# An eight-core decoder layer: other sums of squares and w_ada slots ahead of the V stage, and another order of work between the output projection and the first expert ids

**Profiler page.** How to read it: one execution, slowest core, us unless ns; L and a number is a source line. 1 busy time by engine, 2 the same in 40 slices (tenths; PEclk the granted TensorE clock), 3 DMA queues, 4 the chain that set the end, 5 groups by cost and what they waited for, 6 DMA issues and landing times.

```text
span 417.5 us, 3773 instructions; the slowest of 8 cores (407.3 to 417.5 us)
## 1 busy us (share of the span) xinstructions
PE 303.3 (73%) x1316; PEld 185.5 (44%) x1316; DVE 254.1 (61%) x588; ACT 94.8 (23%) x198; POOL 83.1 (20%) x116
## 2 busy tenths in 40 slices
PE   4599979999999799998799393553624455344744
PEld 2448858867888677635785171110201111010210
DVE  1399596457786669734725694488444965444453
ACT  5342313453333525312210110030000200000002
POOL 3021010101023111000452223331413313223000
PEclk9758878898999989988955798765866856668778
DMA  7999999997899973898299999999999999999981
GB/s 204 318 277 340 291 355 324 283 334 223 293 299 255 303 249 124 279 299 306 89 287 331 339 334 345 332 345 340 341 329 334 338 344 331 348 339 343 338 306 29
DMA packets 18146, 123.36 MB, mean 295 GB/s; under 512 B 2542, under 2 KB 2798, under 8 KB 4432
## 3 DMA queue, kind: packets, MB, share of 16 engines
q0 software_dynamic: 13072, 90.55, 65.2%
q1 hardware_dynamic: 4400, 31.90, 24.1%
q10 hardware_dynamic: 656, 0.69, 0.7%
HBM read 122.84 MB, written 0.29 MB: 295 GB/s over the span
## 4 chain that ended last, share of the span: by engine, by line
DMA 39%; PE 34%; DVE 14%; issue 5%; ACT 4%; POOL 3%; POOLq 0%; DVEq 0%; ACTq 0%
DMA uv_rows<-in_peer_uv,ids 35%; PE ps L1005 5%; PE ps L1007 5%; PE ps L1006 5%; DMA a_raw<-in_w_ada 4%; DVE uv_rows L966 3%; PE ps L1287 3%; PE ps L1114 2%; POOL uv_rows L437 2%; PE ps L1088 2%; PE ps L1124 2%; DVE a_raw L674 2%; PE ps L1197 2%; PE ps L1134 2%; PE ps L1146 1%
## 5 line engine op out<-in xcount | busy, mean ns | idle before, releaser
L1287 PE MATMUL ps<-uv_rows,diag 128*64 128x512 f32 x256 | 91.4, 879 | 87.7 <-DVE diag L978 87.7
L966 DVE CUSTOM_DVE_ANT_0 uv_rows<-uv_rows,ps 128x1024 f32<-128x1024 f32 x64 | 77.4, 1221 | 83.2 <-DMA uv_rows<-in_peer_uv,ids 83.1
L437 POOL DMA_INDIRECT uv_rows<-in_peer_uv,ids x64 | 60.2, 940 | 165.8 <-PE ps L1287 112.4
L1287 PEld LDWEIGHTS ps<-uv_rows,diag 128*64 128x64 f32 x256 | 24.4, 199 | 152.4 <-DVE diag L978 102.7
L674 DVE CUSTOM_DVE_ANT_0 a_raw<-a_raw,silu_row 128x1024 f32<-128x1024 f32 x48 | 57.0, 1220 | 4.5 <-DMA a_raw<-in_w_ada 4.5
L617 ACT ACTIVATE act_sb<-dots 128x4 f32<-128x4 f32 (+2 forms) x19 | 3.9, 205 | 169.0 <-DVE dots L966 169.0
L691 DVE TENSOR_TENSOR w_lo<-w_raw,w_hi 128x1024 fp32r<-128x1024 f32 x16 | 19.5, 1221 | 21.4 <-ACT w_hi L476 21.3
L1247 PEld LDWEIGHTS ps<-h,w_pq 128*128 128x128 f32 x192 | 28.2, 239 | 1.6 <-issue 1.6
L393 POOL DMA_DIRECT2D a_raw<-in_w_ada x16 | 8.8, 549 | 100.1 <-DVE mod_sum L674 100.1
L1247 PE MATMUL ps<-h,w_pq 128*128 128x64 f32 x192 | 28.4, 324 | 0.0
L1005 PE MATMUL ps<-ht_hi,w_hi 128*128 128x512 f32 x64 | 26.3, 411 | 0.0
(11 more groups left out here) (241 smaller groups left out, 395.9 us busy)
## 6 DMA issues: line engine op xcount, KB each, us to landing
a_raw<-in_w_ada POOLq DMA_DIRECT2D x16, 1024.0 KB, 9.0
a_raw<-in_w_ada SPq DMA_DIRECT2D x8, 1024.0 KB, 16.1
w_raw<-in_w_kq SPq DMA_DIRECT2D x8, 1024.0 KB, 11.9
w_pq<-in_w_pq SPq DMA_DIRECT2D x4, 2048.0 KB, 15.2
wo_sb<-in_w_o POOLq DMA_DIRECT2D x4, 1024.0 KB, 14.6
w_raw<-in_w_v SPq DMA_DIRECT2D x3, 1024.0 KB, 17.5
xt<-in_xt_in SPq DMA_DIRECT2D x4, 576.0 KB, 7.7
w_raw<-in_w_v SPq DMA_DIRECT2D x2, 512.0 KB, 14.9
```

What stands on the lines that cost most here:

```text
L437: pool.indirect_dma_start(uv_rows[:, n % UV_SLOTS, :], None, peer_uv, bass.IndirectOffsetOnAxis(ap=ids[:, n:n + 1], axis=0)).then_inc(uv_l ...
L966: V.tensor_tensor_reduce(uv_rows[:, slot, 0:D], uv_rows[:, slot, 0:D], ps[:, 5:7, :].rearrange("p a n -> p (a n)"), 1.0, 0.0, ALU.mult, AL ...
L1287: done = mm(ps[half * OWN:(half + 1) * OWN, 0, :], diag[:, g % DIAGS, e, :], uv_rows[:, slot, D + half * HALF:D + (half + 1) * HALF], star ...
```

**Timings so far.**

| | before |
|---|---|
| median of 3 runs | 416.46 us (416.35 to 416.63) |
| profiled execution, its own time | 419.31 us |
| span of its slowest core (core 6) | 417.5 us |
| spans of the cores | 407.3 to 417.5 us |
| TensorE busy in the span | 303.3 us (73%) |
| VectorE busy | 254.1 us (61%) |
| DMA | 123.36 MB, mean 295 GB/s |
| chain that ended last: DMA, TensorE, VectorE | 39%, 34%, 14% |
| of it, gathers into uv_rows | 35% |

**Reference program.**

```python
mod = silu(c) @ w_ada + b_ada                       # 1024 -> 6 * 1024, in float32
sh1, sc1, gt1, sh2, sc2, gt2 = split(mod)
h = rmsnorm(x, g_pre_mix) * (1 + sc1) + sh1         # x: 512 tokens x 1024
y = hybrid_mixer(h)     # input projection, 4 differential and 8 forgetting heads, output projection
x = x + gt1 * rmsnorm(y, g_post_mix)
h = rmsnorm(x, g_pre_ffn) * (1 + sc2) + sh2
q = (h @ w_pq).reshape(512, 8, 2, 128)              # 8 heads, two halves of a query
s = einsum('thpd,pnd->thpn', q, sub_keys)           # 128 keys for each half
sv, si = top_k(s, 16)
cand = sv[..., 0, :, None] + sv[..., 1, None, :]    # 16 x 16 sums
top_s, pos = top_k(cand, 16)                        # 16 experts of 16384 for each token and head
ids, g = expert_of(si, pos), softmax(top_s)
out = einsum('thkd,thk->td', peer_v[ids], g * gelu(einsum('thkd,td->thk', peer_u[ids], h)))
x = x + gt2 * rmsnorm(out, g_post_ffn)
```

**Change tried.** Before the V stage VectorE adds up all eight squares, and TensorE takes the column sums of one tile; the bias matmuls and their copies come earlier, and the matmuls that fill TensorE's waits are other ones. The first eight w_ada loads use five slots, two of them in v_sb. In the attention units VectorE has three w_ada tiles in each; the other eight are spread over the stretch from the output projection to the choice of experts, the last two behind the ids of choice 0. The fifth modulation vector (the gate of the second sub-layer) and what is made of it come later. The ids of choice 0 come in two parts, the first eight from the 8x8 sums of the best eight of each half. Three output projections stand ahead of the last turning of probabilities, and the shift matmuls are divided otherwise. The load of w_pq[0] has an earlier wait. The diff, cut:

```diff
 A_SLOTS, W_SLOTS, SPLIT_SLOTS, UV_SLOTS, SQ_SLOTS = 3, 3, 2, 11, 4
 ADA_UNITS = 24
-LATER_TILES = [4, 3, 3, 4, 4, 4, 5, 5]
+MODS_AFTER = {2: 2, 5: 3}
+GATE2_GROUP = 2
 ADA1 = 8
-DVE_SUMMED = 6
+ADA1_SLOTS = 5
 V_SPLITS = KD
 LAST_BANKS = [2, 0, 1, 3, 4, 5, 6, 7]
...
+            sb("ht_lo_home", [P, KD, T], F32, s)
             w_pq0 = sb("w_pq0", [P, KD, 4, P], F32, s)
...
         rstd_diag = sb("rstd_diag", [OWN, OWN])
-        shift_spread = sb("shift_spread", [P, KD, OWN])
+        shift_spread = h_own
         query = sb("query", [P, 2, 4 * OWN])
         top_v = sb("top_v", [P, 2, TOPK])
...
+        def ada_slot(a):
+
+            if a < ADA1:
+                slot = a % ADA1_SLOTS
+                if slot >= A_SLOTS:
+                    return v_sb[:, 2 * (slot - A_SLOTS):2 * (slot - A_SLOTS) + 2, :].rearrange("p a d -> p (a d)")
+            else:
+                slot = (a - ADA1) % A_SLOTS
+            return a_raw[:, slot, :]
+
         block = ctx.enter_context(nc.Block())
         forget = slice(FOX_HEADS)
...
             def load_ada(a):
-                if a >= A_SLOTS:
-                    sp.wait_ge(ada_step, 2 * (a - A_SLOTS + 1))
-                sp.dma_start(a_raw[:, a % A_SLOTS, :], w_ada[a]).then_inc(a_loaded[a % A_SLOTS], 16)
+                if a >= ADA1_SLOTS:
+                    sp.wait_ge(ada_step, 2 * (a - ADA1_SLOTS + 1))
+                sp.dma_start(ada_slot(a), w_ada[a]).then_inc(a_loaded[a % ADA1_SLOTS], 16)
...
+            sp.wait_ge(lo_done, V_SPLITS + UNITS - 1)
+            sp.wait_ge(q_rows_mm, UNITS - 1)
+            sp.dma_start(w_pq_sb[0][:, :, :, :], w_pq[0]).then_inc(pq_loaded[0], 16)
             sp.wait_ge(split_used, V_SPLITS + UNITS)
-            for j in range(2):
-                sp.dma_start(w_pq_sb[j][:, :, :, :], w_pq[j]).then_inc(pq_loaded[j], 16)
+            sp.dma_start(w_pq_sb[1][:, :, :, :], w_pq[1]).then_inc(pq_loaded[1], 16)
             sp.wait_ge(ada_step, 2 * ADA_UNITS)
             sp.dma_start(w_pq_sb[2][:, :, :, :], w_pq[2]).then_inc(pq_loaded[2], 16)
...
-                    act.wait_ge(sq_used, k - SQ_SLOTS + 1 if k < SQ_SLOTS + 2 else k - SQ_SLOTS - 1)
+                    act.wait_ge(sq_used, 1 if k < SQ_SLOTS + 2 else k - SQ_SLOTS)
                 act.activation(sq[:, k % SQ_SLOTS, :], xt[:, k, :], ACT.Square).then_inc(sq_ready, 1)
-                if k == 1:
+                if k == 3:
...
+            act.activation(bias_row[:, 0:HALF], ps[0:N_DIFF, 5, :], ACT.Copy)
+            act.activation(bias_row[:, HALF:BIAS_LEN], ps[0:N_DIFF, 6, 0:BIAS_LEN - HALF], ACT.Copy).then_inc(bias_row_ready, 1)
...
+            query_copy(0)
             act.wait_ge(h2_ready, 1)
             act.activation(h2[:, :, 1, :], h2[:, :, 0, :], ACT.Copy).then_inc(h2_twice, 1)
...
-            act.wait_ge(gate2_mm, 1)
-            act.activation(gate2[:, :], ps[:, 3, :], ACT.Copy).then_inc(gate2_ready, 1)
             for g, size in enumerate(GROUPS):
                 at = slice(group_first[g], group_first[g] + size)
                 act.wait_ge(u_used, group_first[g] + size)
                 act.activation(act_sb[:, at], dots[:, at], ACT.Gelu_apprx_tanh).then_inc(gelu_done, 1)
+                if g == GATE2_GROUP - 1:
+                    act.wait_ge(mod_ready, 4)
+                    for k in range(KD):
+                        done = act.activation(gate2_spread[:, k, :], ident[:, :], ACT.Copy, scale=mod[:, 5, k:k + 1])
...
+            dve.wait_ge(sq_ready, 2)
+            V.tensor_tensor(sq_sum[:, 1, :], sq[:, 0, :], sq[:, 1, :], ALU.add).then_inc(sq_used, 1)
+            for k in range(2, KD):
                 dve.wait_ge(sq_ready, k + 1)
-                if k >= 4:
-                    dve.wait_ge(sq_used, k - 3)
-                last_sum = sq[:, k - 2, :] if k < 4 else sq_sum[:, k % 2, :]
-                V.tensor_tensor(sq_sum[:, k % 2, :], last_sum, sq[:, k % SQ_SLOTS, :], ALU.add).then_inc(sq_used, 1)
-            dve.wait_ge(sq_used, DVE_SUMMED - 2)
-            V.tensor_tensor(sq_sum[:, 0, :], sq_sum[:, 0, :], sq_sum[:, 1, :], ALU.add).then_inc(sq_used, 1)
+                dve.wait_ge(sq_used, k - 1)
+                V.tensor_tensor(sq_sum[:, k % 2, :], sq_sum[:, (k + 1) % 2, :], sq[:, k % SQ_SLOTS, :], ALU.add).then_inc(sq_used, 1)
             ada_n = [0]
...
                 if u >= 1:
                     spread_sums(u - 1)
+                if u > N_DIFF:
+                    forget_bias(u - N_DIFF)
                 ada_tile()
+                if u == 7:
+                    dve.wait_ge(q_rows_mm, UNITS)
+                    dve.wait_ge(mod_ready, 2)
+                    V.tensor_copy(shift_spread[:, :, :], mod[:, 3, :].unsqueeze(2).to_broadcast([P, KD, OWN])).then_inc(shift_ready, 1)
                 ada_tile()
                 if u >= 1:
...
                 if u == 2:
                     query_sums()
-                if u >= N_DIFF:
-                    forget_bias(u - N_DIFF)
-                if u + 1 < UNITS:
-                    for n in range(LATER_TILES[u] - 3):
-                        ada_tile()
-                if u in (2, 4, 6):
-                    mod_out(u // 2 + 1)
+                if u == N_DIFF:
+                    forget_bias(0)
+                if u in MODS_AFTER:
+                    mod_out(MODS_AFTER[u])
             row_max(UNITS - 1)
             spread_sums(UNITS - 1)
             probs_out(UNITS - 1)
...
-            dve.wait_ge(mod_ready, 3)
-            V.tensor_copy(shift_spread[:, :, :], by_dim(3)).then_inc(shift_ready, 1)
-            for n in range(LATER_TILES[UNITS - 1] - 3):
-                ada_tile()
-            mod_out(5)
+            mod_out(4)
+            ada_tile()
+            ada_tile()
             dve.wait_ge(y_sum_mm, 1)
...
+            ada_tile()
             dve.wait_ge(x1_turned, 1)
+            dve.wait_ge(mod_ready, 3)
             V.tensor_tensor(h2_pre[:, :, :].rearrange("p (h b) t -> p b h t", h=2), ps[:, 4, :].rearrange("p (b h t) -> p b h t", h=2, t=OWN),
                             mod[:, 4, :].rearrange("p (h b) -> p b h", h=2).unsqueeze(3).to_broadcast([P, KD // 2, 2, OWN]), ALU.mult).then_inc(x1_scaled, 1)
...
+            ada_tile()
...
             def apart():
...
+                square = [P, EARLY, EARLY]
+                dve.wait_ge(key_scores, 1)
+                for p in range(2):
+                    steps.count(V.max(top_v[:, p, 0:8], s(p)))
+                steps.wait()
+                apart()
+                for p in range(2):
+                    steps.count(V.max_index(top_i[:, p, 0:8], top_v[:, p, 0:8], s(p)))
+                steps.count(V.tensor_tensor(early_cand[:, :, :], top_v[:, 0, 0:8].unsqueeze(2).to_broadcast(square),
+                                            top_v[:, 1, 0:8].unsqueeze(1).to_broadcast(square), ALU.add))
+                steps.wait()
+                steps.count(V.tensor_copy(top_f[:, :, 0:8], top_i[:, :, 0:8]))
+                steps.after(V.max(best[:, 0:8], flat(early_cand)))
+                apart()
+                steps.after(V.max_index(pos[:, 0, 0:8], best[:, 0:8], flat(early_cand)))
+                decode(0, 0, EARLY, EARLY)
+                apart()
+                steps.count(V.match_replace(flat(early_left), best[:, 0:8], flat(early_cand), REMOVED))
+                for p in range(2):
+                    steps.count(V.match_replace(left[:, p, :], top_v[:, p, 0:8], s(p), REMOVED))
+                steps.wait()
+                apart()
+                for p in range(2):
+                    steps.count(V.max(top_v[:, p, 8:16], left[:, p, :]))
+                steps.wait()
+                apart()
+                for p in range(2):
+                    steps.count(V.max_index(top_i[:, p, 8:16], top_v[:, p, 8:16], left[:, p, :]))
+                steps.wait()
+                V.tensor_copy(top_f[:, :, 8:16], top_i[:, :, 8:16]).then_inc(level1_done, 1)
+
+            def later_ids():
+
+                flat = lambda tile: tile[:, :, :].rearrange("p a b -> p (a b)")
...
+                steps.after(V.tensor_tensor(cand[:, :, :], top_v[:, 0, :].unsqueeze(2).to_broadcast(square),
+                                            top_v[:, 1, :].unsqueeze(1).to_broadcast(square), ALU.add))
+                steps.after(V.tensor_copy(cand[:, 0:EARLY, 0:EARLY], early_left[:, :, :]))
+                steps.after(V.max(best[:, 8:16], flat(cand)))
+                apart()
+                V.tensor_scalar(neg_best[:, 0:1], best[:, 0:1], -1.0, None, ALU.mult).then_inc(best_ready, 1)
+                steps.after(V.max_index(pos[:, 0, 8:16], best[:, 8:16], flat(cand)))
+                dve.wait_ge(level1_done, 1)
+                decode(0, EARLY, TOPK, TOPK)
+
             def level2(j):
                 flat = lambda tile: tile[:, :, :].rearrange("p a b -> p (a b)")
-                if j >= 1:
...
                 steps.after(V.max(best[:, 0:8], flat(cand)))
                 apart()
```

(147 more changed lines are left out.)

6 lines of the change are left out of this document (removed).

**Estimate beforehand.** It took the DMA engines to bound the kernel from the first gather on: gather start plus bytes after it. 416.5 - 9.4 + 12.4 = 419.5 us; it predicted 419.2 us, 8 times in 10 between 414.8 and 423.0.

**Outcome.** Slower: a run takes 3.9% more time than it did.

| | before | changed |
|---|---|---|
| median | 416.54 us (416.35 to 416.66) | 432.65 us (431.94 to 433.41) |
| ratio, 95% interval | 1 | 1.0388 (1.0367 to 1.0408) |
| profiled execution, its own time | 419.31 us | 432.23 us |
| span of its slowest core | 417.5 us (core 6) | 430.4 us (core 7) |
| mean over the 8 cores: first query matmul of the attention units (V stage over) | 81.6 us | 85.3 us |

The last five rows are worked out from the traces of all eight cores of each profiled execution. The kernel is 16.1 us slower by the medians. The profiled execution of the kernel before was 2.8 us over its median, so the traces show 12.9 us of it (419.31 against 432.23); the other 3.2 us stand in no trace. Of the 12.6 us of mean span, 11.5 lie behind the first gather. The gathers themselves begin no sooner.

What follows compares the result with a forecast made beforehand.

Steps and rivals of the forecast that it cites:

- the give-back: After the first gather: loads of w_pq[2] and w_pq[3], 4.2 MB, fall into the full DMA stretch, costing 12.4 us at 338 GB/s.
- What bounds the end: From the first gather on: DMA engines are the limit, 0.99 busy at 338 GB/s; time is gather start plus bytes after it.
- So the gathers start about 9 us sooner.: Ahead of the first gather: gains in the V stage and the tail together bring the gathers about 9 us sooner.
- 5 us for the V stage: V stage as a whole: fewer column sums, earlier bias matmuls and five slots counted as a gain of 5 us.
- the 3 us forecast: Start of the V stage: with the bias matmuls gone from in front of the first V matmuls, it begins about 3 us sooner.
- The chain's piece of 18.02 us for a w_ada load: V stage: a later break for a w_ada tile issued at 33.26, where DMA engines are full; five slots only reorder it.
- The rival outcome: V stage gives about 9 us by an earlier clock rise and no w_ada wait, ending at 415.5 us; faster: chance 0.25.
- The tail, about 4 us in three terms: Tail before the gathers: shift matmuls in gaps 0.5 us, query copy ahead of h2 copy 0.6, early ids about 2.8.
- its main term: Sorting before the first gather: the 8x8 early ids save about 2.8 us of 6.5 us.
- Its four gains, 5, 0.5, 0.6 and 2.8 us: Ahead of the gathers: V stage 5 us, shift matmuls in gaps 0.5, query copy ahead of h2 copy 0.6, early ids 2.8.
- the sum, 419.5: Whole kernel: 416.5 us less 9.4 gained ahead of the gathers plus 12.4 given back makes 419.5 us.

**Why the prediction missed: right about the give-back, wrong about the gain.**

It forecast 419.2 us, slower, between 414.8 and 423.0. The kernel took 432.65 us, where the kernel before took 416.54. Two kernels are compared below by the means over the eight cores unless a core is named. On another chip the changed kernel took 1.032 times what the kernel before took there; the runs that put a part of the change back are read against that.

- **What bounds the end.** The prediction said that from the first gather on, the DMA engines set the time, so the end is the start of the gathers plus the bytes behind it. Right in the main: over 140 us of that stretch the slowest core moved 338 GB/s before and 339 after. Four traces with the same 71.65 MB in the stretch took 223.1 to 225.9 us for it, so here the rule holds to within 3 us.
- **The main cause of the loss.** The last w_ada tiles went behind the expert ids of choice 0, and the loads of w_pq[2] and w_pq[3], 4.2 MB, wait for the last tile. They went from a stretch where the DMA engines had room into the full one. The prediction put 12.4 us on this; the stretch grew by 11.5 us, and its bytes from 67.44 to 71.65 MB. With all w_ada tiles back in their old places the bytes were 67.46 MB again, the stretch shrank from 223.1 to 211.0 us and the time by 13.6 us, to 0.999 of the kernel before. With only w_pq[3] moved out of the stretch (69.55 MB) the time fell by 7.4 us.
- **The step that failed: "So the gathers start about 9 us sooner."** They started at 200.6 us, 199.5 before. On another chip it was 198.3.
- **Its largest term, 5 us for the V stage, was the wrong one.** The stage's first matmul did come 2.7 us sooner, near the 3 us forecast, but the stage ended 3.7 us later (85.3 against 81.6 us), because TensorE then waited 8.2 us in it instead of 2.7. On another chip it waited 8.4 us; the stage ended at 82.1 there, at a granted clock of 0.97 instead of 0.86 from 50 us on. The DMA engines were full from 20 to 60 us in both kernels, and on core 7 moved 12.7 MB before and 12.5 after. In the changed kernel VectorE, and behind it TensorE, waited for the fourth w_ada load, which landed at 43.0 us instead of 35.8. An earlier start of the arithmetic brings no bytes sooner: the sixth w_ada load landed at 51.2 us before and 51.6 after. The prediction named that the engines were full there and counted the gain all the same. With three slots instead of five the ratio was 1.0327 against 1.0317, so the slots gave nothing.
- **How much there was to gain.** The chain's piece of 18.02 us for a w_ada load is the time from issue to landing and not time lost. TensorE's waits in the whole stage were 2.3 us on that core and 2.7 us in the mean, so a start 2.7 us sooner and no wait at all would have given 5.4 us. The rival outcome, 415.5 us by a stage that gives 9 us, would have needed a faster clock besides; the clock from 50 us on was 0.83 before and 0.86 after, and the waits grew.
- **What made the fourth w_ada load late.** The early bias matmuls let the bias table's 1 MB load start 10 us sooner, from another queue, ahead of w_v and w_ada loads that were needed first: on core 7 one w_v load landed at 37.5 us instead of 31.0, in the mean at 37.1 instead of 32.0. With the bias table's load held back to its old time it landed at 33.8 and the fourth w_ada load at 37.5, but then the wait was for the sixth, which landed at 52.6, and TensorE still waited 7.2 us in the stage. The kernel took 3.2 us less (1.0241), by its slowest core; in the profiled executions the mean span was no shorter. So this load is a small part of the loss. The Trainium skill, page "DMA: Bandwidth & Descriptors", section "Queues, rings and completion order", says that each DMA engine takes turns, packet by packet, between the queue rows that have work. By that rule a load from GpSimd's queue passes loads that wait in SyncE's; the landing times of the w_v load on core 7 agree (31.0, 37.5, and 33.9 with the load held back).
- **The tail, about 4 us in three terms.** Right in its main term: from key scores to the first gather 4.5 us instead of 7.3, where 2.8 us were forecast. With the tiles back, so that nothing new stood in the way, the time from the end of the V stage to the first gather was 114.4 us against 118.0 before, a gain of 3.6 us.
- **The sum.** Its four gains, 5, 0.5, 0.6 and 2.8 us, make 8.9 us, and the sum took 9.4; this slip of 0.5 us is small beside the miss, and so is the 0.3 us between the sum, 419.5, and the forecast.
- **A wait the prediction didn't see.** Spreading the tiles also starved GpSimd's queue: the loads of the forgetting heads' cumulative sums stand behind a w_ada load that needs the 32nd tile, and came 14 us later, about 3 of them because the units themselves were later. VectorE waited for them 4.2 to 11.4 us, depending on the core, where it had been 1.3 to 3.3. The effect was largest on the two slowest cores, 3 and 7 (9.1 and 11.4 us), and the slowest core sets the time. With the tiles back it was 2.1 to 3.5 us. How much of the 13.6 us is this wait and how much the bytes was not separated by a run of its own; in the means the stretch behind the first gather is 12.1 us of it.
- **What stays open.** In the means the V stage cost 3.7 us, the way from it to the first gather gave 2.6, and the stretch behind cost 11.5: 12.6 us. The medians differ by 16.1 us. Of the other 3.5 us the traces show only 0.3, on the slowest core; 3.2 us are the distance of the traced executions from their medians and have no cause shown.

**What to carry to other kernels.**

Before counting a stage's earlier start or a shorter load as a gain, add up how long the busiest engine waits in that stage (here 2.7 us, beside a load of 18 us on the chain), and ask whether its last wait is for bytes from full DMA engines; an earlier start then only lengthens the wait. When work of an engine with idle time is moved later, list everything that waits for its count: slots, and every load that stands behind such a wait in an in-order queue. A load pushed from an idle into a full DMA stretch costs its bytes at the full rate, here 2.9 us for each MB (12.1 us for 4.2 MB).

**What the runs showed of the hardware that was not expected.**

- The bias table's load, 1 MB issued as two of 512 KB, goes with a low rate of all DMA engines together at full busy share. The low row moves with the load: with the early load, core 7 moved 262 GB/s at 30 to 40 us (269 with three slots) and 350 at 40 to 50; with the late one 265 (kernel before) and 260 at 40 to 50. On all eight cores the low row was 259 to 282 GB/s with the early load and 260 to 290 with the late one. What makes it slow was not tried.
- A load can land much later with the same loads ahead of it in its queue: 1 MB of w_v took 24.7 us from issue to landing before and 29.8 us after, in the mean over the cores, with 1 MB more coming from another queue; with that held back it took 26.4 us.
- The cores of one program do not keep together: the first gather came between 195.5 and 203.1 us before, between 197.3 and 207.1 after, and between 189.7 and 205.2 with the tiles as before. A better mean didn't become a better slowest core there: over eight executions the mean span was 408.6 us, against 412.1 for the kernel before on that chip, and the ratio was 0.999. Why they drift apart was not tried.
